# Delta rule: the engines' order within a head, the scan's place among the levels, and the block transfers

### What does this kernel compute?

```python
def gated_delta_chunked(q, k, v, g, beta, s0):
    b, n, h, _ = q.shape
    dv = v.shape[-1]
    nc = n // CHUNK

    def chunks(t):
        return t.reshape(b, nc, CHUNK, h, -1).transpose(0, 3, 1, 2, 4)

    q, k, v = chunks(q), chunks(k), chunks(v)
    g = g.reshape(b, nc, CHUNK, h).transpose(0, 3, 1, 2)
    beta = beta.reshape(b, nc, CHUNK, h).transpose(0, 3, 1, 2)
    gc = jnp.cumsum(g, axis=-1)
    incl = jnp.tril(jnp.ones((CHUNK, CHUNK), dtype=bool))
    strict = jnp.tril(jnp.ones((CHUNK, CHUNK), dtype=bool), -1)
    decay = jnp.exp(jnp.where(incl, gc[..., :, None] - gc[..., None, :], -jnp.inf))
    kb = k * beta[..., None]
    m = jnp.where(strict, jnp.einsum('bhnid,bhnjd->bhnij', kb, k) * decay, 0.0)
    rhs = jnp.concatenate([v * beta[..., None], kb * jnp.exp(gc)[..., None]], axis=-1)
    sol = lax.linalg.triangular_solve(m + jnp.eye(CHUNK, dtype=m.dtype), rhs,
                                      left_side=True, lower=True, unit_diagonal=True)
    u, w = sol[..., :dv], sol[..., dv:]
    attn = jnp.where(incl, jnp.einsum('bhnid,bhnjd->bhnij', q, k) * decay, 0.0)
    g_last = gc[..., -1]

    def step(state, xs):
        q_i, k_i, u_i, w_i, a_i, gc_i, gl_i = xs
        v_new = u_i - jnp.einsum('bhck,bhkv->bhcv', w_i, state)
        o_i = (jnp.einsum('bhck,bhkv->bhcv', q_i * jnp.exp(gc_i)[..., None], state)
               + jnp.einsum('bhij,bhjv->bhiv', a_i, v_new))
        k_dec = k_i * jnp.exp(gl_i[..., None] - gc_i)[..., None]
        state = state * jnp.exp(gl_i)[..., None, None] + jnp.einsum('bhck,bhcv->bhkv', k_dec, v_new)
        return state, o_i

    xs = tuple(jnp.moveaxis(t, 2, 0) for t in (q, k, u, w, attn, gc, g_last))
    state, o = lax.scan(step, s0, xs)
    o = o.transpose(1, 0, 3, 2, 4).reshape(b, n, h, dv)
    return o, state
...
    o_cf, s_cf = gated_delta_chunked(qc, kc, vc, g_cf, be_cf, s0)
    o_lf, _ = gated_delta_chunked(ql, kl, vl, g_lf, be_lf, s_cf)
    o_cb, s_cb = gated_delta_chunked(flip(qc), flip(kc), flip(vc), flip(g_cb), flip(be_cb), s0)
    o_lb, _ = gated_delta_chunked(flip(ql), flip(kl), flip(vl), flip(g_lb), flip(be_lb), s_cb)
```

### What was edited?

- The inverse and its transpose of a head lie in one buffer, interleaved by unit (`inverses_at`). One transfer stores GpSimd's result, instead of four, and eight transfers of 16 KB load it back, instead of 16 of 8 KB. GpSimd clears the buffer after its result is there, and not before it starts.
- The 16 stores of the next head's diagonal blocks are split: eight (the first direction) stand between the store of the inverse and its load, eight behind the load.
- `rows` no longer multiplies a matrix of ones by a matrix that ScalarE scaled (`gates`, eight activations per head, is gone): it multiplies a column of the gates, broadcast over 128 columns, by the mask.
- The scan's four steps, and the pieces that prepare the head after next, are put at other places in the orders of TensorE, VectorE and ScalarE. `products` and `strict` of VectorE become `strict` and `attention`: the matrix comes first.

```diff
@@ -616,13 +616,14 @@
                        pe="turned cums")
 
         NU = 8
-        rg, dec, mb, xb, xt, atl = (cut(T2 + 1024 * k, NU, P) for k in range(6))
+        last_u, dec, mb = (cut(T2 + 1024 * k, NU, P) for k in range(3))
+        atl = cut(T2 + 5120, NU, P)
         state = cut(T2 + 6144, 2, P)
         vnew = cut(T2 + 6400, P), cut(T2 + 6528, P)
         assert T2 + 6656 <= S13 and S13 + 384 <= GATE2_AT
 
         PREFETCH_SLOT = window_at["mg2", GATES2_DN] % SLOTS
-        in_ring = [ring[:, (PREFETCH_SLOT + 1 + k // 3) % SLOTS, 1024 * (k % 3):1024 * (k % 3 + 1)].rearrange("p (u n) -> p u n", n=P) for k in range(9)]
+        in_ring = [ring[:, (PREFETCH_SLOT + 1 + k // 3) % SLOTS, 1024 * (k % 3):1024 * (k % 3 + 1)].rearrange("p (u n) -> p u n", n=P) for k in range(7)]
         atts = [cut(R2 + 512 * k, 4, P) for k in range(4)]
         mbs = mb, cut(R2 + 2048, NU, P), in_ring[6]
         lower_t = cut(R2 + 3072, 4, P)
...
@@ -631,10 +632,12 @@
         vtms = cut(Y_AT + Y_KR * 512, 4, P), misc[:, 0:512].rearrange("p (t n) -> p t n", n=P)
         ob0, ob1 = pT[:, 0, :].rearrange("p (t n) -> p t n", n=P), cut(AB_AT + 256, NT, P)
         pbuf, kbe, vb = in_ring[3:6]
-        xbs, xts = (xb, in_ring[7]), (xt, in_ring[8])
+        inverses_at = [cut(T2 + 3072, 2 * NU, P), ring[:, (PREFETCH_SLOT + 3) % SLOTS, 1024:3072].rearrange("p (u n) -> p u n", n=P)]
+        xks = [v.rearrange("p (u k) n -> p u k n", k=2) for v in inverses_at]
 
 
         BLOCK, NBLK = 16, P // 16
+        both_blocks = consts[0:NBLK * NU, 2 * P + 256:2 * P + 768]
         m_blocks, x_blocks, xt_blocks, x_outer = (consts[0:NBLK * NU, 2 * P + 256 * k:2 * P + 256 * (k + 1)] for k in range(4))
         diag_stored, blocks_landed, blocks_stored, diag_landed = (new_sem(n) for n in (
             "diagonal_blocks_stored", "diagonal_blocks_landed", "inverse_blocks_stored", "inverses_landed"))
...
@@ -2658,17 +2671,17 @@
             heads = latent["dn", "dve"]
             second = heads[1]
             second.masks()
-            second.products()
             second.strict()
+            second.attention()
             split_gate2(dve, GATES2_DECAY + 2)
             heads[0].first_pair()
             split_gate2(dve, GATES2_DECAY + 3)
             for h in range(BC):
                 this, then, before = heads[h], heads[h + 1] if h + 1 < BC else None, heads[h - 1] if h else None
                 after = heads[h + 2] if h + 2 < BC else None
+                this.next_pair(4)
                 if before:
                     before.fresh(0)
-                this.next_pair(4)
                 this.inverse(4, 0)
                 this.inverse(4, 1)
                 if before:
...
@@ -2676,30 +2689,30 @@
                 this.next_pair(5)
                 if before:
                     before.fresh(1)
-                this.inverse(5, 0)
-                if before:
-                    before.step(1)
-                this.inverse(5, 1)
                 if after:
                     after.masks()
                 if before:
-                    before.fresh(2)
+                    before.step(1)
+                this.inverse(5, 0)
+                this.inverse(5, 1)
                 if after:
-                    after.products()
                     after.strict()
                 if before:
+                    before.fresh(2)
                     before.step(2)
+                if after:
+                    after.attention()
                 this.inverse(6, 0)
                 if before:
                     before.fresh(3)
                 this.inverse(6, 1)
                 this.l.end()
-                if then:
-                    then.first_pair()
                 if before:
                     before.step(3)
                     before.scan_end()
                 this.scan_start()
+                if then:
+                    then.first_pair()
             for s in range(CHUNKS):
                 this.fresh(s)
                 split_gate2(dve, GATES2_DN + s)
...
@@ -2712,12 +2725,6 @@
                 self.act, self.h = act, h
                 self.p, self.l, self.s = (Do(act, st, "act", h) for st in (st_dp, st_dl, st_ds))
                 self.t = Do(act, st_dt, "act", h)
-
-            def gates(self):
-                do = self.p
-                if self.h:
-                    do.wait("pe", "rows", self.h - 1)
-                do("rg", self.scaled(rg, lambda d, t: dcon(("le", "ge")[d]), lambda d, t: gT[:, 16 * t + 8 * d + self.h:16 * t + 8 * d + self.h + 1]))
 
             def scaled(self, out, source, factor):
                 for d in range(2):
...
@@ -2804,34 +2811,30 @@
             round_gate2(act, GATES2_DECAY + 3)
             heads[1].transposed()
             heads[0].turned()
-            heads[2].gates()
             for i in (2, 3):
                 keep_gate2(act, GATES2_DECAY + i)
             for h in range(BC):
                 this, then, before = heads[h], heads[h + 1] if h + 1 < BC else None, heads[h - 1] if h else None
                 after = heads[h + 2] if h + 2 < BC else None
-                for l in LV:
+                if h > 1:
+                    heads[h - 2].out()
+                this.product(4, 0)
+                this.product(4, 1)
+                if after:
+                    after.differences()
+                    after.decays()
+                for l in (5, 6):
                     for d in range(2):
                         this.product(l, d)
-                        if l > FIRST:
-                            this.inverse_t(l - 1, d)
-                    if l == 4:
-                        if after:
-                            after.differences()
-                        if h > 1:
-                            heads[h - 2].out()
-                    if after and l == 5:
-                        after.decays()
+                        this.inverse_t(l - 1, d)
                 if after:
                     after.transposed()
                 if then:
                     then.turned()
+                this.scan_keys()
                 this.solved("u")
-                this.scan_keys()
                 this.solved("w")
                 this.l.end()
-                if h + 3 < BC:
-                    heads[h + 3].gates()
             before.out()
             for i in range(GATES2_DN, GATES2_DN + 2):
                 round_gate2(act, i)
...
@@ -2846,13 +2849,13 @@
             def __init__(self, pe, h):
                 self.pe, self.h = pe, h
                 self.p, self.l, self.s = (Do(pe, st, "pe", h) for st in (st_dp, st_dl, st_ds))
-                self.xb, self.xt = xbs[h % 2], xts[h % 2]
                 self.k, self.v, self.q = yv[:, h + Y_K, :], yv[:, h + Y_V, :], lv[:, h + L_Q, :]
 
             def turned(self):
                 do = Do(self.pe, st_dt, "pe", self.h)
                 if self.h + 1 < BC:
                     self.p.wait("act", "mt", self.h + 1)
+                    self.p.wait("dve", "att1", self.h + 1)
                 else:
                     st_dl_wait(self.pe, "act", "w", self.h - 2)
                 for t in range(4):
...
@@ -2864,15 +2867,17 @@
 
             def rows(self):
                 do = self.p
-                do.wait("act", "rg")
                 if self.h == 1:
                     do.wait("act", "mt", 0)
+                    do.wait("dve", "att1", 0)
                 elif self.h == 2:
                     S["dn_turned"].upto(self.pe, "act", "vtm", 0)
                 elif self.h:
                     st_dl_wait(self.pe, "act", "w", self.h - 3)
-                for d in range(2):
-                    last = nc.tensor.matmul(bank(2 + d), ones, wide(rg, d), start=True, stop=True)
+                for d, m in enumerate(("le", "ge")):
+                    for t in range(4):
+                        n = 16 * t + 8 * d + self.h
+                        last = nc.tensor.matmul(bank(2 + d, t * P, P), gT[:, n:n + 1].to_broadcast([P, P]), dcon(m), start=True, stop=True)
                 do("rows", last)
 
             def gram(self):
...
@@ -2998,27 +2995,48 @@
             for h in range(BC):
                 this, then, before = heads[h], heads[h + 1] if h + 1 < BC else None, heads[h - 1] if h else None
                 after = heads[h + 2] if h + 2 < BC else None
-                for l in LV:
-                    for d in range(2):
-                        this.product(l, d)
-                        if l > FIRST:
-                            this.turn_inverse(l - 1, d)
-                    if h > 1 and l == 4:
-                        heads[h - 2].out()
-                    if after and l == 4:
-                        after.rows()
-                    if after and l == 5:
-                        after.gram()
-                    scan_between(before, l, 0)
-                    this.inverses(l, 0)
-                    scan_between(before, l, 1)
-                    this.inverses(l, 1)
-                    if l == 6:
-                        if after:
```

(158 more changed lines are left out.)

8 lines of the change are left out of this document (3 added, 5 removed).

### What did one profiled run look like?

One profiled execution on the slowest core, in us unless ns is written; L12 is line 12 of the kernel. 1 busy time (PEld: TensorE's weight loads), 2 busy tenths in 40 slices (PEclk: granted clock), 3 DMA queues, 4 the chain that ended last, 5 costly groups with the idle time before them and its releaser, 6 DMA issues. The chain is left out here.

```text
span 4110.7 us, 61940 instructions
## 1 busy us (share of the span) xinstructions
PE 3933.9 (96%) x25598; PEld 3558.5 (87%) x25598; DVE 2777.6 (68%) x4377; ACT 1899.4 (46%) x2941; POOL 147.2 (4%) x316
## 2 busy tenths in 40 slices
PE   8999989999999999987879999999999999999998
PEld 8999977999998889776778999888888888888887
DVE  8888663668767777454446654998676666666666
ACT  4444473443454234364534444155555555555554
POOL 0000000000000000014420000000000000000000
PEclk9999999999999999998889999999999999999999
DMA  8888634358855544220013644538545545545542
GB/s 313 322 322 320 217 124 152 113 193 286 311 185 211 193 166 144 103 86 10 13 46 131 210 164 140 188 155 317 220 174 215 213 182 205 216 189 194 225 190 103
DMA packets 166456, 766.85 MB, mean 187 GB/s; under 512 B 41376, under 2 KB 59424, under 8 KB 96928
## 3 DMA queue, kind: packets, MB, share of 16 engines
q1 hardware_dynamic: 166176, 762.90, 50.1%
HBM read 738.19 MB, written 24.64 MB: 186 GB/s over the span
## 5 line engine op out<-in xcount | busy, mean ns | idle before, releaser
L3651 PE MATMUL ps<-pieces,gact_parts 128*128 128x512 f32 x3072 | 701.8, 389 | 0.2 <-DVE gact_parts L3766 0.2
L3651 PEld LDWEIGHTS ps<-pieces,gact_parts 128*128 128x128 f32 x3072 | 574.7, 188 | 119.9 <-DVE gact_parts L3766 0.6
L3624 PE MATMUL ps<-hp_parts,pieces 128*128 128x512 f32 x1664 | 588.9, 399 | 0.0
L897 PE MATMUL ps<-x_rounded,ring_rounded 128*128 128x256 f32 x1952 | 545.6, 280 | 0.0
L3745 DVE TENSOR_TENSOR pieces<-ring,pieces 128x512 fp32r<-128x512 f32 x464 | 320.9, 692 | 263.1 <-ACT pieces L3693 262.0
L3626 PE MATMUL ps<-hp_parts,pieces 128*128 128x256 f32 x1664 | 467.3, 281 | 0.0
L3693 ACT ACTIVATE pieces<-ring 128x512 fp32r<-128x512 f32 x464 | 293.4, 632 | 351.8 <-PE ps L3626 243.4
L3693 ACT ACTIVATE pieces<-area 128x512 fp32r<-128x512 f32 x460 | 289.8, 630 | 273.2 <-PE ps L3651 190.5
L3745 DVE TENSOR_TENSOR pieces<-area,pieces 128x512 fp32r<-128x512 f32 x460 | 317.2, 690 | 134.5 <-ACT pieces L3693 126.1
L3624 PEld LDWEIGHTS ps<-hp_parts,pieces 128*128 128x128 f32 x1664 | 312.7, 188 | 77.7
L897 PEld LDWEIGHTS ps<-x_rounded,ring_rounded 128*128 128x128 f32 x1952 | 369.1, 189 | 0.0
(11 more groups left out here) (579 smaller groups left out, 8931.2 us busy)
## 6 DMA issues: line engine op xcount, KB each, us to landing
ring<-u_dram SPq DMA_DIRECT2D x128, 1024.0 KB, 6.6
area<-v_dram SPq DMA_DIRECT2D x115, 1024.0 KB, 8.9
ring<-w_mod_dram SPq DMA_DIRECT2D x96, 1024.0 KB, 7.2
ring<-w_mg_dram SPq DMA_DIRECT2D x80, 1024.0 KB, 4.8
ring<-w_z_dram SPq DMA_DIRECT2D x77, 1024.0 KB, 5.4
ring<-w_branch_dram SPq DMA_DIRECT2D x80, 512.0 KB, 4.0
ring<-w_out_dram SPq DMA_DIRECT2D x32, 1024.0 KB, 4.9
ring<-w_y_dram SPq DMA_DIRECT2D x20, 1024.0 KB, 4.8
```

Source lines behind the costliest of these rows:

```text
L897: return nc.tensor.matmul(out, rest, hn_rounded[:, k, :], start=False, stop=last)
L3624: both = nc.tensor.matmul(bank(s).rearrange("p (a t) -> p a t", t=T), piece[:, b, 0, k * P:(k + 1) * P], hp2[:, :, c, :], start=(j == 0 an ...
L3651: last = nc.tensor.matmul(out, gact[:, 1 - k, ga, s, t * P:(t + 1) * P], piece[:, b, va, :], start=(s == 0 and w == 0), stop=(s == GROUP - ...
```

### How long did it take before?

| what | value |
|---|---|
| time, median of 3 runs | 4113.94 us (4110.23 to 4114.64) |
| the profiled execution's own time | 4112.44 us |
| its span | 4110.7 us |
| TensorE matmul busy | 3933.9 us, 96% |
| VectorE busy | 2777.6 us, 68% |
| ScalarE busy | 1899.4 us, 46% |
| GpSimd busy | 147.2 us, 4% |
| TensorE clock granted, mean | 0.98 |

### Did it help?

New time over old: 0.9819, so faster.

The kernel after took 4037.94 us (median of 4 runs, 4034.01 to 4043.33), the kernel before 4113.18 us: a ratio of 0.9819 with a 95% interval of 0.9802 to 0.9836, 75 us less. The forecast was 4053 us, with a range of 4041 to 4071 us.

What follows compares the result with a forecast made beforehand. The prediction took a ring through GpSimd, SyncE and DRAM to bound the eight heads; seven turns saving 57 us and head 0 starting 4 us earlier gave about 61 us less, so 4053 us, range 4041 to 4071.

Steps and rivals of the forecast that it cites:

- the main mechanism: In the delta rule's eight heads, a ring through GpSimd, SyncE and DRAM is the limit; the change shortens its 37.7 us turn.
- Seven turns save 57 us: In the eight heads, each turn of the ring falls from 37.7 to 29.5 us, 8.2 us saved seven times.
- TensorE needs 27 us plus about 3 us of waits, which the spread scan steps should trim: TensorE's work per head at full clock, plus waits on VectorE and ScalarE; both limits lie near 29 to 30 us.
- Head 0 starts 4 us earlier: Ahead of the eight heads, head 0's loads are halved too, so it starts 4 us earlier.
- Nothing behind the stretch has spare time that would swallow this: Behind the eight heads TensorE is over 90% busy, so the gain of about 61 us is kept.
- The danger that was named: In the heads, slower-issued loads and TensorE waiting for VectorE keep a turn at 38 us or more: 4120 us; slower 0.02.

### Why was the prediction too high?

The forecast was 4053 us, within 4041 to 4071. The kernel took 4037.94 us, 3 us below the range, and gained 75 us where 61 were forecast. The direction and the main mechanism were right. What failed is the sum of the gain. It was made of seven turns (57 us) and an earlier start (4 us), and put nothing on the end of the last head and nothing on the stretch behind the heads. These two gave 5.4 and 9.0 us, the start gave 7.6, and the seven turns gave 53.1 us, 4 less than they were credited with, which hid a part of the miss.

**Main cause of the outcome.** In the delta rule's eight heads a ring of GpSimd, SyncE and DRAM sets the pace: invert the 16x16 blocks, store them, load them into the matrices, store the next head's blocks, load those. The new transfers store the inverse once instead of four times, load it in eight pieces instead of sixteen, put half of the next head's stores ahead of these loads, and clear the buffer behind the inversion. One turn fell from 37.8 to 30.2 us, and the eight heads from 288.9 to 229.8 us. With the new transfers alone, and all other orders as before, the kernel took 4064.9 us, 47 of the 75 us. With the new orders alone it took 4104.6 us, 7 us. The remaining 20 us or so need both: in the heads the orders gained 0.7 us with the old transfers and 17.7 us with the new ones (247.5 to 229.8 us). Of the parts of the new transfers only GpSimd's clearing was measured apart (11.5 us); what the single store, the halved loads and the split stores are worth each is read from their durations.

**"Seven turns save 57 us": 53.1 us, and the last head's end was left out.** The turn was summed to 28.7 us and set at 29.5; it measured 30.2 on average. In the turn of 30.3 us that was looked at link by link, GpSimd took 14.3 us where 13.6 were set, and the eight loads took 4.6 instead of 3.8 us. The last head has a store and loads behind the last turn, and these fell from 11.3 to 6.0 us, so that its end, from the last inverse's store to the last solve, fell from 37.0 to 31.6 us. The eight heads together gained 59.1 us. That the ring limits, before and after, is shown from two sides. With the old transfers and the new orders TensorE's waits for other engines nearly vanish, and its wait for the loads grows from 38.8 to 68.5 us, with only 0.7 us gained in the heads. And with GpSimd's clearing of 1.8 us put back ahead of the inversion in the kernel after, each turn grows by 1.4 us, TensorE's wait for the loads from 17.4 to 23.1 us, and the kernel by 11.5 us.

**"TensorE needs 27 us plus about 3 us of waits, which the spread scan steps should trim": the trimming was not an extra.** The sum credited the whole 57 us to the transfers. With the transfers alone a turn stays at 33.3 us, although the clock granted to TensorE is then 1.00 in the middle heads: 29.5 us of waits for ScalarE and VectorE remain over the heads, and in one turn the next head's matrix comes from VectorE nearly 6 us after SyncE could have stored it (1969.6 against 1963.8 us). The waits are not beside the ring but in it, as the matrix of the next head is one of its links. Adding the rows from a broadcast column, which spares ScalarE eight scalings per head, brought the kernel to 4056.8 us; the rest came with the other new orders (of the scan steps, the matrix and ScalarE), which were not measured one by one.

**"Head 0 starts 4 us earlier": 7.6 us.** From the last matmul of the latent attention to head 0's first product the kernel before took 76.5 us, the kernel after 68.9. The new transfers gave nearly what was forecast for the halved loads: 3.6 us with them alone (72.9 us). The orders act there too, which the sum did not count: alone they gave 2.4 us (74.1 us), and on top of the transfers 4.0 us. A wait of 2.1 us for ScalarE, which had scaled the first heads' matrices in that place, is there with the old orders and gone with the new ones. TensorE's wait for VectorE's matrix in the preparation fell from 7.0 to 5.2 us, but the transfers alone had already brought it to 5.4.

**"Nothing behind the stretch has spare time that would swallow this": true, but it gained 9 us of its own, and the sum had 0.** From the last solve to the end the kernel before took 1970.6 us, the kernel after 1961.6 and 1960.3 in two profiles, and all kernels with the new orders 1960 to 1965, all with the old ones 1970 to 1971. The change to ScalarE's order reaches past the heads: it now scales the last head's keys before it copies u and w, so w reaches TensorE after a wait of 0.9 instead of 2.3 us. In the 10 us from the last solve the mean granted clock was 0.73 in the kernel before, between TensorE's two levels of 1.2 and 2.4 GHz, and 1.00 in the kernel after, and 34 matmuls were started there instead of 64. With only this order put back for the last head the wait was 2.3 us again, the clock 0.83, and the stretch to the end took 1964.7 us: by this one profile 3 to 4 of the 9 us come from it. The medians (4040.6 against 4037.9 us) can't tell the two kernels apart. That an idle TensorE falls back to the lower level is how the Trainium skill describes it (TensorE: Matmul & The Clock Gate, "Part 1: The HAM clock gate"); the traces of these three kernels agree, with 0.73 and 0.83 behind the longer wait and 1.00 behind the shorter. With the new orders and the old transfers, though, the wait was 0.9 us as well and the clock 0.83, so the length of this wait does not decide it alone. Another 3.3 us lie between the branches' sums and the stretch behind the output projection (220.3 us before, 217.0 after); there TensorE waits 3.9 us for rounded weights in the kernel before and 2.5 us with the new orders alone, and the clock of the 10 us from the end of the sums is 0.83 against 1.00. Every kernel with the new orders has it (216.9 to 217.1 us), also the one with only the last head's keys put back, and no kernel with the old orders (220.3 to 222.3 us). But no code of that place was changed, and what causes it stays open.

**The danger that was named did not come.** The prediction feared that loads of twice as many pieces would take twice as long to issue, and that the new order would make TensorE wait for VectorE, so that a turn would stay at 38 us. Loads of 256 pieces of 64 bytes cost SyncE no more than loads of 128: 0.48 us each in the quickest turns, as before. The Trainium skill says as much of descriptors, for another path of issuing (DMA: Bandwidth & Descriptors, "Anatomy of one DMA"): many can be made before the added cost shows. In three of the eight heads the eight loads took 4.6 to 5.1 us, in the others 3.7 to 4.0. TensorE's waits for VectorE in the heads came to 4 us, where the kernel before had 11.

**Ahead of the change there is only chance.** The stretch up to the end of the latent attention ended at 1774.7 us in the profile before, and at 1781.3 and 1771.2 us in two profiles of the kernel after.

### What carries over to other kernels?

When a chain through several engines and DRAM sets the period, write it down link by link with its durations, and include the links that other engines supply (here VectorE's next matrix): shortening the transfers alone stops at the next late link. A change of order that gains next to nothing while another chain limits (0.7 us in the heads here) can be worth much more once that chain is short (17.7 us here), so the two have to be measured together as well as apart. When turns are summed, count what stands ahead of the first and behind the last of them too: the last head's transfers gave 5.4 us that no turn holds. And follow a changed order to its last use: here a copy that came 1.4 us sooner at the end of a stage saved 3 to 4 us behind it.

### What was not expected of the hardware?

- SyncE took 0.48 us to issue a load of 256 pieces, and 0.48 us for one of 128 (3.81 us for eight, 7.61 us for sixteen). What counted was the number of transfers.
- A wait of TensorE that was 1.4 us longer (2.3 against 0.9 us) cost two to three times its length: with ScalarE's order put back for the last head, the mean granted clock of the 10 us around the wait was 0.83 instead of 1.00, and the stretch to the end grew by 3.1 to 4.4 us.
- The shorter wait was no safeguard. With the new orders and the old transfers TensorE waited 0.9 us at the same place, and the mean granted clock of the 10 us around it was 0.83.
- A granted clock of 1.00 in the heads did not mean a faster kernel. With the transfers alone it was 1.00 in the middle heads and the turn 33.3 us; in the kernel after it was 0.94 to 1.00 in the middle heads and the turn 30.2 us. TensorE's waits were many and at most 2.9 us long in the first, and fewer but up to 4.8 us long in the second; that this made the difference in the clock was not tested.
